# Ring places of the weights at pitches of 4112 and 4104 bytes, low input parts 16 bytes further on

**Profile.** One profiled execution on the slowest core, in us unless ns is written; L12 is line 12 of the kernel. 1 busy time (PEld: TensorE's weight loads), 2 busy tenths in 40 slices (PEclk: granted clock), 3 DMA queues, 4 the chain that ended last, 5 costly groups with the idle time before them and its releaser, 6 DMA issues.

```text
span 3214.2 us, 64278 instructions
## 1 busy us (share of the span) xinstructions
PE 3124.6 (97%) x27018; PEld 3047.6 (95%) x27018; DVE 2486.0 (77%) x3828; ACT 1774.4 (55%) x2727; POOL 3.0 (0%) x6
## 2 busy tenths in 40 slices
PE   6989999998999999999999999999999999998999
PEld 6889999998999999989999989999979999997999
DVE  8998899999887766896676577667667667679766
ACT  4556655666564545674454556455455455467544
POOL 0000000000000000000000000000000000000000
PEclk8999999999999999999999999999999999999999
DMA  7457578544757455536555535556544555553553
GB/s 292 160 171 252 188 270 310 172 149 157 246 175 232 162 190 189 163 122 201 188 183 189 189 127 190 187 177 197 187 142 161 187 189 184 190 184 107 181 188 127
DMA packets 164352, 598.97 MB, mean 186 GB/s; under 512 B 18240, under 2 KB 18272, under 8 KB 163936
## 3 DMA queue, kind: packets, MB, share of 16 engines
q1 hardware_dynamic: 164064, 594.86, 55.7%
HBM read 593.74 MB, written 1.05 MB: 185 GB/s over the span
## 4 chain that ended last, share of the span: by engine, by line
PE 83%; DVE 12%; ACT 2%; issue 2%; DMA 1%; SPq 0%; DVEq 0%; ACTq 0%
PE ps L503 26%; PE ps L505 26%; PE ps L504 26%; DVE wlo L462 3%; PE ps L516 1%; PE ps L510 1%; PE ps L511 1%; ACT whi L450 1%; DVE fa L1883 1%; PE ps L1457 0%; ACT h L2062 0%; DMA land<-w_ada 0%; DMA land<-w_in 0%; DVE land L669 0%; DVE tmps L702 0%
## 5 line engine op out<-in xcount | busy, mean ns | idle before, releaser
L505 PE MATMUL ps<-h,wlo 128*128 128x256 f32 x5184 | 1449.5, 280 | 0.0
L503 PE MATMUL ps<-h,whi 128*128 128x256 f32 x5136 | 1444.6, 281 | 2.3 <-DVE wlo L462 1.2
L504 PE MATMUL ps<-h,whi 128*128 128x256 f32 x5136 | 1435.9, 280 | 0.3 <-issue 0.3
L462 DVE TENSOR_TENSOR wlo<-land,whi 128x1024 fp32r<-128x1024 f32 (+1 forms) x1026 | 1216.6, 1219 | 199.4 <-ACT whi L450 197.9
L450 ACT ACTIVATE whi<-land 128x1024 fp32r<-128x1024 f32 (+1 forms) x1026 | 1031.7, 1047 | 211.9 <-PE ps L505 182.2
L505 PEld LDWEIGHTS ps<-h,wlo 128*128 128x128 f32 x5184 | 976.4, 188 | 0.0
L503 PEld LDWEIGHTS ps<-h,whi 128*128 128x128 f32 x5136 | 967.6, 188 | 5.3 <-DVE wlo L462 3.1
L504 PEld LDWEIGHTS ps<-h,whi 128*128 128x128 f32 x5136 | 967.6, 188 | 1.2 <-issue 0.5
L505 PE MATMUL ps<-y,wlo 128*128 128x256 f32 x1472 | 411.4, 280 | 0.0
L504 PE MATMUL ps<-y,whi 128*128 128x256 f32 x1472 | 411.4, 280 | 0.0
L503 PE MATMUL ps<-y,whi 128*128 128x256 f32 x1472 | 411.4, 279 | 0.0
(11 more groups left out here) (488 smaller groups left out, 3210.2 us busy)
## 6 DMA issues: line engine op xcount, KB each, us to landing
land<-w_gu SPq DMA_DIRECT2D x352, 512.0 KB, 3.5
land<-w_dn SPq DMA_DIRECT2D x176, 512.0 KB, 3.5
land<-w_in SPq DMA_DIRECT2D x136, 512.0 KB, 3.7
land<-w_ada SPq DMA_DIRECT2D x96, 512.0 KB, 4.5
land<-w_up SPq DMA_DIRECT2D x88, 512.0 KB, 4.0
land<-hg_in SPq DMA_DIRECT2D x64, 512.0 KB, 3.5
land<-w_down SPq DMA_DIRECT2D x44, 512.0 KB, 4.1
land<-ple_gate SPq DMA_DIRECT2D x32, 512.0 KB, 4.2
```

What stands on the lines that cost most here:

```text
L462: dve.tensor_tensor(w.lo, g.slot(n), w.hi.bitcast(F32), ALU.subtract).then_inc(*D_("w_lo", n))
L503: pe.matmul(out, w.hi, x.hi, start=first, stop=False, skip_group_check=skip)
L504: pe.matmul(out, w.hi, x.lo, start=False, stop=False, skip_group_check=skip)
L505: return pe.matmul(out, w.lo, x.hi, start=False, stop=last, skip_group_check=skip)
```

**Timings so far.**

| | before |
|---|---|
| time, median of 3 | 3217.73 us (3215.43 to 3219.63) |
| span of the profiled execution | 3214.2 us |
| TensorE matmul busy | 3124.6 us, 97% |
| VectorE busy | 2486.0 us, 77% |
| ScalarE busy | 1774.4 us, 55% |
| DMA, mean share of 16 engines on the weights' queue | 55.7% |

**Computes.**

```python
h = rmsnorm(x, g_pre) * (1.0 + scale) + shift
proj = h @ w_in                                  # and da_w_o, mla_w_*, sc_w_o, cf_w_o, w_mix_out
a, b = jnp.split(h @ w_up, 2, axis=-1)
y = (jax.nn.silu(causal_dwconv(a, ffn_conv)) * b) @ w_down
...
def swiglu(x, w_gu, w_down):                     # twice in each of 4 further layers
    g, u = jnp.split(x @ w_gu, 2, axis=-1)
    return (jax.nn.silu(g) * u) @ w_down
```

**Patch.** The places of `land` and `wlo` get a pitch of 1028 elements (4112 bytes), those of `whi` 1026 elements (4104 bytes); a tile still has 1024 elements. The low part of `h` begins 2052 elements behind the high part and no longer 2048. The pad ahead of `x` grows, a gap follows `h`, and the unused columns inside the constants shrink, which moves the buffers that follow. No instruction, order or wait is changed.

```diff
+LANDING, FIRST_PART = TILE + 4, TILE + 2
...
-                    ("maskT", 128), ("lev", 192), ("sign", 1), ("free", 95), ("inv", 1), ("rst", 256), ("eps", 1), ("spare", 14)]:
+                    ("maskT", 128), ("lev", 192), ("sign", 1), ("free", 72), ("inv", 1), ("rst", 256), ("eps", 1), ("spare", 13)]:
...
-            self.land = inner.enter_context(nc.sbuf_tensor("land", [128, self.NL * TILE], F32))
-        self.wlo = sb("wlo", self.NL * TILE, F32R)
-        self.whi = sb("whi", self.NH * TILE, F32R)
-        sb("pad", 8)
+            self.land = inner.enter_context(nc.sbuf_tensor("land", [128, self.NL * LANDING], F32))
+        self.wlo = sb("wlo", self.NL * LANDING, F32R)
+        self.whi = sb("whi", self.NH * FIRST_PART, F32R)
+        sb("pad", 80)
         self.x = sb("x", NC * T)
-        self.h = operand(sb("h", 2 * NC * T, F32R)[:, :])
+        self.h = operand(sb("h", 2 * (NC * T + 4), F32R)[:, :])
+        sb("gap", 4)
...
-            a = len(turns) % self.NH * TILE
+            a = len(turns) % self.NH * FIRST_PART
...
-        a = self.ring[n] % self.NL * TILE
+        a = self.ring[n] % self.NL * LANDING
...
-        b = self.ring[n] % self.NL * TILE
+        b = self.ring[n] % self.NL * LANDING
```

**Predicted.** The prediction took TensorE's matmuls, 83% of the chain, as the bound. It summed 0 from TensorE, 0 to 5 us less from the split and 0 to 2 us more from transfers to 3216 us, range 3194 to 3231 us.

**Effect.** The kernel takes 3249.83 us (median of 3, 3248.56 to 3250.37) where it took 3217.73 us: 32.1 us or 1.0% slower, ratio 1.01 with a 95% interval of 1.0082 to 1.0118. The profiled execution has a span of 3246.8 us, 32.6 us more. The time lies above the range that was forecast, 3194 to 3231 us.

The account below looks back on a forecast made before the run.

Parts of the forecast that it names:

- The bound: Whole kernel: TensorE's matmuls make 83% of the chain that ended last, VectorE 12%.
- I therefore take no gain here: TensorE's matmuls: no gain from the new addresses in the likeliest case, as matmuls on `ra` take 282 ns beside 280 ns.
- 0 from TensorE: TensorE's term in the forecast sum: the new addresses change its matmul time by 0 us.
- an existing clash of addresses: TensorE's matmuls: weights and inputs might clash within about 11 ns of each matmul, up to 290 us over 27018 matmuls.
- The evidence that was used: TensorE's matmuls: 282 ns on `ra`, said to have partly pitches of 258 elements, beside 280 ns on `h`, against a clash.
- The other side: Matmuls with the low part of `h`: about 2 ns longer each, 10 us over 5136, to 3228 us; slower had chance 0.21.

**Why the prediction was wrong.**

**The bound was right.** The forecast took TensorE's matmuls for the bound and said that only the time of an access at another address could matter. VectorE's subtraction stayed at 1219 to 1218 ns, ScalarE's copy at 1047 to 1048 ns, transfers did not become dearer, and the loss lies in the matmuls alone: TensorE's busy time grew by 34.7 us while its idle time shrank by 2.1 us.

**The step that failed was "I therefore take no gain here": the sum had 0 from TensorE, and it was 34.7 us more.** The forecast asked only whether an existing clash of addresses might go away; that the old layout might be a fast one that the change gives up was not asked of the matmuls as a whole. The main cause of the 32.1 us is that the time from one matmul's start to the next depends on the distance between the address of the input that is read and that of the weights. Before, every ring place had a distance of 32 bytes modulo 128 (what remains of it after dividing by 128) to nearly every input, modulo 512 as well, and the three matmuls of each product followed each other after 116.78 ns. After the change only some 400 of these 22,600 matmuls keep that distance to both the weights in use and the next ones, and the mean becomes 118.32 ns: 1.54 ns x 22,600 = 35 us. That the distance matters and not an address is shown by two kernels: with `x`, `h` and the buffers behind them alone moved by 32 bytes it took 3235.71 us, and with the weights moved along by the same 32 bytes 3217.11 us, the time of the kernel before. A third pair shows the same on single inputs: with `y` and `ra` 64 bytes further on their matmuls were 120.0 ns apart on average; 512 bytes further on they were back at 116.7 and 116.8 ns.

**The evidence that was used was blind.** It was that matmuls on `ra`, which lies elsewhere, last 282 ns where those on `h` last 280 ns. But a duration covers overlapping matmuls, and it hardly moves with their spacing: with the change the durations rose by 0 to 2 ns, and the 282 ns on `ra` stayed while the spacing went from 117.0 to 118.0 ns. Besides, the row was misread. None of its 928 matmuls reads at a pitch of 258 elements, and all have the same 32 bytes to the weights as those on `h`, so that the comparison had no other distance in it. The matmuls at pitches of 258 elements are 432 others, of 258 columns each. They are 120.2 ns apart on average in the kernel before, from 116.8 ns at 16 bytes to 122.9 ns at 24 bytes (18 matmuls each), and 120.0 ns at 32 bytes. That is a hint in the trace of before that spacing and distance go together, but no more: these have more columns and other neighbours.

**The other side was seen, but a third of its size, and its size was luck.** The way to slower was priced at 10 us, from 2 ns on the matmuls with the low part of `h`. That part alone, with all other distances kept, costs 8.4 us (3225.81 us). It is spread over the three matmuls of each product (117.5, 117.8 and 117.0 ns to the next start, after 116.8 ns for each) and not 2 ns on one. What was left out were the pitches of the weights' places, 27.4 us alone (3244.88 us), and the 32 bytes by which `x`, `h` and the buffers behind them moved, 18 us alone. The three do not add up: 8.4 + 27.4 + 18 = 54 us against 32 us together.

**What stays open.** That it is TensorE's own two reads, the input's and the next weights', that hinder each other is inferred and not shown. The effect follows their distance; it is there while VectorE and ScalarE idle (116.7 to 118.5 ns) as while they work (116.9 to 118.3 ns), and where no DMA packet is under way (116.8 to 118.4 ns). The Trainium skill, "SBUF — State Buffer", section "Who interferes with whom", has TensorE read the input and the weights through two independent ports and says that TensorE never waits on anyone. As far as other engines and transfers go these spacings agree; on ports this case can say nothing, but the spacing does depend on how the two operands lie to each other, and so a reader should not take "independent" for "at any addresses alike". Nor is it clear why the distance of 32 bytes, reached now and then amid mixed distances, gives 118 ns and not 116.8 ns, nor why 64 bytes gave 116.6 ns in one such kernel and 117.6 ns when kept throughout. The distance modulo 128 is therefore not the whole rule. A larger modulus does not mend it: with the pitches alone, the 1424 matmuls at 32 bytes modulo 512 were still 117.8 ns apart. Whether the neighbouring matmuls decide was not tried.

About 10 ns of each matmul are still unexplained: the forecast reckoned 106.7 ns from one column per cycle at 2.4 GHz, a rate that no run here shows by itself, and the best layout has 116.8 ns. The Trainium skill, "TensorE: Matmul & The Clock Gate", section "Back-to-back issue gap", gives N / 2.4 + 2.5 ns for a matmul by itself, 109.2 ns here as an estimate, and says that with weight loads between them both set the spacing; this trace's 116.8 ns lies above that formula.

**What to carry to other kernels.**

In this kernel, where TensorE is the bound and both weights and inputs of its float32r matmuls stream from on-chip memory, the distance between their addresses was a tuning size: between the four distances kept here the spacing differs by up to 2.7% (116.8 to 120.0 ns). Whether other shapes or data types behave so was not measured; it is worth a trial where TensorE is the bound. What held here: one and the same distance for all ring places, by pitches that are whole multiples of 512 bytes, with 32 bytes the best of the four; and when a buffer grew, moving those behind it by 512 bytes kept their speed. Judge such a change by the matmuls started in an undisturbed stretch, not by the durations of single ones. And before a residue of time is called a clash that a change may cure, ask whether the present layout is already the good one.

**What the runs showed of the hardware that was not expected.**

- The spacing of 128x128 by 256-column float32r matmuls was 116.8 ns where input and weights kept a distance of 32 bytes modulo 128, 117.6 ns at 64, and 120.0 ns at 96, at a granted clock of 1.00 (2.4 GHz) in the windows shown.
- Durations of single matmuls do not show it: 280 to 281 ns where the spacing went from 116.78 to 118.32 ns.
- A shift of all buffers together by 32 bytes changed nothing (3217.11 us beside 3217.62 us), nor did a shift of `y` against the weights by 512 bytes (66.21 us for the same 552 matmuls).
- Where no DMA packet was under way the spacing grew as it did elsewhere: 116.8 ns before and 118.4 ns after.
- VectorE, ScalarE and the transfers kept their times with tiles that begin at multiples of 8 and 16 bytes (1218 ns, 1048 ns, 54.5% busy after 55.7%).
